# Odd chunks' matrices in the opposite row half, in a hybrid attention and delta-rule layer

**Profiler page.** The page is one execution under the profiler, slowest core; times in us unless marked ns, Lnnn a source line. Parts: engine busy times, 40 slices in busy tenths (PEclk is TensorE's granted clock), DMA queues, the critical chain, the costliest instruction groups (busy, mean ns, idle before and its releaser), DMA issues.

```text
span 186.7 us, 4846 instructions
## 1 busy us (share of the span) xinstructions
PE 176.2 (94%) x1972; PEld 153.7 (82%) x1972; DVE 122.4 (66%) x293; ACT 94.3 (51%) x182; POOL 89.0 (48%) x53
## 2 busy tenths in 40 slices
PE   7999999899999999999699999998999999999980
PEld 6789999799999987888587778786997887878870
DVE  0895759958726999970128859477366779864671
ACT  4794999746238530237035066562723586241342
POOL 4046548999958640069955405440045055454000
PEclk9999999999999999999999999999999999999999
DMA  6999734657387517896653700603022203620022
GB/s 222 312 322 379 262 123 128 202 171 279 42 204 288 186 59 149 180 258 226 223 173 116 206 24 0 199 29 116 2 75 61 98 8 108 225 114 0 4 112 112
DMA packets 14648, 27.98 MB, mean 150 GB/s; under 512 B 7546, under 2 KB 7930, under 8 KB 14626
## 3 DMA queue, kind: packets, MB, share of 16 engines
q1 hardware_dynamic: 14482, 27.47, 46.6%
q10 hardware_dynamic: 144, 0.20, 0.3%
HBM read 25.83 MB, written 1.84 MB: 148 GB/s over the span
## 4 chain that ended last, share of the span: by engine, by line
PE 75%; DVE 8%; ACT 6%; DMA 5%; issue 4%; SPq 0%; ACTq 0%; DVEq 0%
PE bank L1154 19%; PE bank L1155 17%; PE bank L1156 17%; DMA w_raw<-in_r 3%; PE bank L1365 2%; DMA xt<-in_x 2%; PE bank L1408 2%; DVE u_lo L842 2%; ACT w_hi L561 2%; PE bank L1460 1%; DVE w_lo L758 1%; PE bank L1384 1%; PE bank L1498 1%; PE bank L1324 1%; PE bank L1511 1%
## 5 line engine op out<-in xcount | busy, mean ns | idle before, releaser
L529 POOL TENSOR_TENSOR w_lo<-w_raw,w_hi 128x1024 fp32r<-128x1024 f32 x34 | 82.6, 2442 | 72.8 <-ACT w_hi L561 72.7
L561 ACT ACTIVATE w_hi<-w_raw 128x1024 fp32r<-128x1024 f32 x39 | 41.1, 1058 | 33.2 <-DMA w_raw<-in_ak 12.7
L1154 PE MATMUL bank<-u_hi,w_hi 128*128 128x256 f32 x144 | 41.5, 288 | 0.0
L1155 PE MATMUL bank<-u_hi,w_lo 128*128 128x256 f32 x144 | 40.7, 283 | 0.0
L1156 PE MATMUL bank<-u_lo,w_hi 128*128 128x256 f32 x144 | 40.7, 283 | 0.0
L1154 PEld LDWEIGHTS bank<-u_hi,w_hi 128*128 128x128 f32 x144 | 27.6, 191 | 0.7 <-POOL w_lo L529 0.4
L1155 PEld LDWEIGHTS bank<-u_hi,w_lo 128*128 128x128 f32 x144 | 27.6, 192 | 0.0
L1156 PEld LDWEIGHTS bank<-u_lo,w_hi 128*128 128x128 f32 x144 | 27.6, 192 | 0.0
L1154 PE MATMUL bank<-w_hi,u_hi 128*128 128x512 f32 x48 | 19.7, 410 | 0.0
L1156 PE MATMUL bank<-w_lo,u_hi 128*128 128x512 f32 x48 | 18.8, 391 | 0.0
L1155 PE MATMUL bank<-w_hi,u_lo 128*128 128x512 f32 x48 | 18.7, 390 | 0.0
(11 more groups left out here) (214 smaller groups left out, 326.1 us busy)
## 6 DMA issues: line engine op xcount, KB each, us to landing
w_raw<-in_wo SPq DMA_DIRECT2D x8, 512.0 KB, 3.5
w_raw<-in_k SPq DMA_DIRECT2D x4, 512.0 KB, 6.6
w_raw<-in_r SPq DMA_DIRECT2D x4, 512.0 KB, 5.3
w_raw<-in_v SPq DMA_DIRECT2D x4, 512.0 KB, 4.4
w_raw<-in_ga SPq DMA_DIRECT2D x4, 512.0 KB, 5.4
w_raw<-in_aq SPq DMA_DIRECT2D x4, 512.0 KB, 7.0
w_raw<-in_ak SPq DMA_DIRECT2D x4, 512.0 KB, 5.6
w_raw<-in_av SPq DMA_DIRECT2D x4, 512.0 KB, 5.7
```

Source lines behind the costliest of these rows:

```text
L529: nc.gpsimd.tensor_tensor(w_lo[n % SLOTS][:, :, :], w_raw[n % RAW_SLOTS][:, :, :], w_hi[n % SLOTS][:, :, :].bitcast(f32), ALU.subtract).th ...
L561: A(w_hi[n % SLOTS][:, :, :], w_raw[n % RAW_SLOTS][:, :, :], ACT.Copy).then_inc(hi_done, 1)
L1154: mm(out, a_hi, b_hi, start=first, stop=False, skip_group_check=True)
L1155: mm(out, a_lo, b_hi, start=False, stop=False, skip_group_check=True)
```

**Starting point.**

| | before |
|---|---|
| median of 3 runs, us | 187.75 (187.52 to 188.71) |
| profiled execution, us | 188.46 |
| its span in the profile, us | 186.7 |
| TensorE matmul busy | 176.2 us, 94% |
| VectorE busy | 122.4 us, 66% |
| ScalarE busy | 94.3 us, 51% |
| GpSimd busy | 89.0 us, 48% |
| granted TensorE clock, mean | 0.999 |

**Task.**

```
def step(state, inp):
    r_t, w_t, k_t, v_t, kk_t, a_t = inp
    sa = jnp.einsum('bhvk,bhk->bhv', state, -kk_t)
    state = (state * w_t[:, :, None, :]
             + sa[..., None] * (kk_t * a_t)[:, :, None, :]
             + v_t[..., None] * k_t[:, :, None, :])
    return state, jnp.einsum('bhvk,bhk->bhv', state, r_t)
```

**Modification.** For odd chunks the matrix of head `par` is written to the opposite half of the rows, and stays there through `a_neg`, the inverse, the right side and the solve. The A products of both banks are issued in one function, even and odd chunks by turns, so that four consecutive products use four combinations of input row half and output half. Both banks are needed at its start and both are filled at its end. Bank `odd` now holds chunks `odd` and `odd + 2`, so VectorE's scaling writes with a different stride, and the norms `nrm` are laid out to match.

```diff
+        def rows_of(c, par):
+            at = 64 * (par ^ c % 2)
+            return slice(at, at + 64)
...
-                            dst = nrm[64 * par:64 * par + 64, :].rearrange("p (t b a) -> p t b a", t=TT, b=2)
+                            dst = nrm[rows_of(cc, par), :].rearrange("p (t b a) -> p t b a", t=TT, b=2)
...
-                    d = d_neg[:, 8 * j:8 * j + 8].unsqueeze(2).to_broadcast([P, 8, C])
-                    empty(V.tensor_tensor(a_neg[:, 8 * j:8 * j + 8, :], units8(bank), d, ALU.mult), item)
+                    a4, b4 = (x.rearrange("p (t b a) c -> p b t a c", t=TT, b=2)[:, j] for x in (a_neg, d_neg[:, :].unsqueeze(2)))
+                    empty(V.tensor_tensor(a4, bank[:, :].rearrange("p (t a c) -> p t a c", t=TT, c=C),
+                                          b4.to_broadcast([P, TT, PAIRS, C]), ALU.mult), item)
...
-            def a_matrix(half):
-                bank = free_bank(pe, ("A", half))
+            def a_matrix():
+
+                both = [free_bank(pe, ("A", odd)) for odd in range(2)]
                 pe.wait_ge(kr_done, 2)
                 pe.wait_ge(bk_done, 2)
                 for n in range(8):
-                    c, p = 2 * half + n // PAIRS, n % PAIRS
-                    u = p * CHUNKS + c
-                    for par in range(2):
-                        ins = mm(bank[rows(par), n * C:(n + 1) * C], kr[rows(par), u, 0, :], bk[rows(par), u, 0, :],
-                                 start=True, stop=True)
-                fill(ins, ("A", half))
+                    t, p = n // PAIRS, n % PAIRS
+                    for odd in range(2):
+                        c = 2 * t + odd
+                        u = p * CHUNKS + c
+                        for par in range(2):
+                            ins = mm(both[odd][rows_of(c, par), n * C:(n + 1) * C], kr[rows(par), u, 0, :], bk[rows(par), u, 0, :],
+                                     start=True, stop=True)
+                        if n == 7:
+                            fill(ins, ("A", odd))
...
-                    ins = mm(bank[rows(par), p * C:(p + 1) * C], lr[:, c % 2, h, 0:C], sav[:, c % 2, h, :],
+                    ins = mm(bank[rows_of(c, par), p * C:(p + 1) * C], lr[:, c % 2, h, 0:C], sav[:, c % 2, h, :],
                              start=(p == 0), stop=(c == 0), skip_group_check=True)
...
-                        ins = mm(bank[rows(par), p * C:(p + 1) * C], kr[rows(par), p * CHUNKS + c, 0, :],
+                        ins = mm(bank[rows_of(c, par), p * C:(p + 1) * C], kr[rows(par), p * CHUNKS + c, 0, :],
                                  state[rows(par), c % 2, p, :], start=False, stop=True, skip_group_check=True)
...
-                        ins = mm(both[par][0:C, p * C:(p + 1) * C], u_inv[rows(par), c * PAIRS + p, :], r_neg[rows(par), p, :],
+                        ins = mm(both[par][0:C, p * C:(p + 1) * C], u_inv[rows_of(c, par), c * PAIRS + p, :], r_neg[rows_of(c, par), p, :],
                                  start=True, stop=True)
...
                 elif kind == "A":
-                    a_matrix(*args)
+                    if args[0] == 0:
+                        a_matrix()
```

**Predicted.** TensorE was taken to set the pace around the change, with the A products on its path. Cutting them from 2.01 to 1.2 us saves 0.8: 187.75 - 0.8 = 186.95, predicted as 187.0 us, range 186.3 to 187.8.

**After the run.** New time over old: 0.9936, so faster.

| | before | after |
|---|---|---|
| median, us (20 runs each) | 187.86 (186.71 to 190.39) | 187.2 (185.35 to 190.26) |
| ratio after to before | | 0.9936, interval 0.9909 to 0.9964 |
| profiled execution, us | 188.46 | 189.46 |
| its span, us | 186.7 | 187.7 |
| mean granted TensorE clock | 0.999 | 0.983 |

The change makes the kernel 0.64% faster: 187.86 x 0.0064 = 1.2 us, with an interval of 0.7 to 1.7 us.

A forecast was written before the change was run, and what follows sets the result against it.

The forecast's parts named there:

- That the A products lie on the path, and nothing takes the saving back: A products, 2.01 us on TensorE: weight projection follows without a gap, so time taken from them should reach the end.
- The size of the saving: A products on four tiles instead of two: 1.2 us, between 1.0 and 1.5, a saving of 0.8 us.
- R and the solves unchanged: R and the solve keep two tiles per pair, their count and shapes, off the diagonal for odd chunks: no effect.
- The strongest way to a slower kernel: Off-diagonal tiles serialise: A products take 4 us, four 0.61 us stretches double, 192.2 us; slower by over 1%: 0.05.
- VectorE and the inverse gain nothing: VectorE's second A multiplication could start at 38.90 instead of 39.14 us; the inverse has slack, so little is gained.
- The wait without a releaser: A TensorE wait of 1.5 us inside line 1408 with no releaser may shift either way.

**Why the prediction was right.**

The main cause of the measured gain: four 64x64 tiles of TensorE work at the same time where two did, which cuts the A products from 2.01 us to 1.09 us, in a stretch of the chain that ended last where TensorE has no idle time (before: from 33.15 to 90.38 us), and that reaches the end. Forecast was a saving of 0.8 us, from 187.75 to about 187.0 us. Measured were 0.92 us in the stretch and, by the ratio of 0.9936, 1.2 us in the kernel (0.7 to 1.7), at a median of 187.2 us. That the time lay in the forecast range of 186.3 to 187.8 us proves little, as before had 187.86 us; the traces and the ratio carry the account.

- **That the A products lie on the path, and nothing takes the saving back.** This held. With the products sorted by tile, one tile at a time, their stretch was 1.32 us longer than before and the kernel 1.28 us slower (ratio 1.0068, 1.0035 to 1.0102). With four tiles it was 0.92 us shorter, and the kernel 1.2 us faster (ratio 0.9936, 0.9909 to 0.9964), whose interval begins at 0.7 us. The stretch from the products to the first small matmuls of the inverse was 46.38 us in both traces. The 0.28 us between 0.92 and 1.2 lie within the interval and have no explanation of their own; both runs agree with the whole of the stretch reaching the end, and their intervals show it no more narrowly than that.
- **The size of the saving.** The prediction took 1.2 us for the products on four tiles, between 1.0 (all four overlap at the pace of the pair) and 1.5 (weight loads of 64 columns one after another); 1.09 was measured. One, two and four tiles gave 52, 31 and 17 ns per instruction. The 1.5 us would have been 23 ns per instruction. The weight loads do not go one after another: in the trace of after the 64 of them are recorded at 129 to 135 ns each, and all begin within about 1 us.
- **The tiles, and not the banks or the layout.** With the new layout kept and only two tiles in turn the ratio was 0.9997 (0.9963 to 1.0032); with the banks alternated on the old diagonal tiles it was 1.0017 (0.9976 to 1.0058) and the products took 2.01 us again.
- **R and the solves unchanged.** The strongest way to a slower kernel was that tiles off the diagonal serialise. They don't: in the trace of after the state part of R for chunks 1 and 3 took 0.61 us each, as before. The prediction read the solves wrongly here: their results all go to rows 0 to 63, so with inputs from either row half they used one diagonal and one off-diagonal tile before the change too, at 0.61 us for 16 instructions, and the change only swaps which head has which. Doubled solves were therefore no open risk. The chain of after:

```profile
121.44 0.61 PE bank L1475 x16
...
152.14 0.61 PE bank L1475 x16
153.55 0.61 PE bank L1485 x16
```

- **VectorE and the inverse gain nothing.** The prediction gave VectorE 0.24 us at the second bank and expected no effect on the time. VectorE gained 0.33 us, and no effect came: the store of the A matrices was issued 0.22 us earlier, no more than the 0.26 us by which this execution had begun the A products earlier, because it stands in the SyncE queue behind a weight transfer.
- **The wait without a releaser.** The idle time of 1.5 us inside the small matmuls of the inverse stayed, 1.49 us before and 1.46 after. The prediction named it only as something that could shift the time; it did not shift with the change, but it does from execution to execution: with one tile at a time the profiled execution had none there, and with the products issued four times over in the old layout one of 3.28 us stood near it. The 20 executions of before spread over 3.7 us and those of after over 4.9; in the traced one of after the low clock behind the stop and a second stop cost 1.56 and 0.42 us. What the wait is, the last section reads from the records of DMA: a load of TensorE's instructions that comes late.

"TensorEngine Tiling (Array Packing)" of the Trainium skill says under Key Properties that different tiles can execute weight loads and matmuls in parallel; this case's traces agree, with 17 ns per instruction on four tiles against 52 on one. "TensorE: Matmul & The Clock Gate" of the Trainium skill says in Part 3 that a weight load overlaps with running matmuls only when the row group differs. The run in which neighbours shared their rows does not bear that out: its stretch was 2.15 us up to the end of the first projection matmul, as with pairs of different row halves, and the measurement decides.

**What to carry to other kernels.**

Where many small matmuls fit a quarter of the array, put neighbours in program order on all four tiles; if the operands fix the row half, the place of the result can still be chosen, and a matrix may stand in the other half as long as every reader follows. What it is worth is read from TensorE's part of the chain: here 0.92 us of 2.01, and no more, because the products are 1% of the time. A test by repetition should keep the pace of the original: a long burst of very short instructions can bring a stop for the next block of instructions (2.44 us here) and a low clock behind it.

**What the runs showed of the hardware that was not expected.**

- TensorE stops when its next block of instructions comes late. On four tiles, at 16 ns per instruction, it stopped for 2.44 us after 220 of 256 products; on two tiles, at 30 ns, the same number ran through. All four executions of the kernel with four times the products on four tiles took 194.6 to 195.8 us, where about 190 had been expected. The profile names no releaser, but the trace has a DMA queue of kind "instruction", whose packets of 16384 bytes are TensorE's by the timing below. One of them begins in that stop:

```profile
q8 instruction: 1, 0.02, 2.4%
```

It landed at 42.22 us, and TensorE went on at 43.62. Six of the eight traces have, nine in all, stops of TensorE of 0.36 us or more without a releaser, and each stop ends 1.30 to 1.50 us after such a packet has landed (before: landed 90.38, went on 91.87; after: 89.32 and 90.67). Each begins after the same numbers of TensorE's matmuls and weight loads, counted from the start of the kernel: 962, 1729, 1986 or 2241, which are 256 apart or three times 256, within one. With the products issued four times over, the 2241st stands at another place of the kernel, and the stop is still behind it. So the stop goes by the count of instructions and by the load, and not by the work. No run changed the loading by itself, and why a packet is late is open.
- Behind some of these stops the granted clock was 0.50 (1.2 GHz). After the stop of 2.44 us it was so for at least the 2.88 us from 44.42, which with what followed cost 1.49 us; after one of 3.28 us (products four times over, old layout) for the 4.70 us from 101.30; after the one of 1.46 us in the trace of after, between 93.0 and 95.6 us. The stop of 1.49 us in the trace of before was followed by none, nor were those of 1.04 and 1.01 us elsewhere. What decides between 1.46 and 1.49 stays open.
- Two tiles that share their rows are as fast together as a diagonal pair and then an off-diagonal pair: 2.15 us for either, up to the end of the first projection matmul.
